# Merge: where and when the gated sum is split into its high and low part

**Trace summary.** The page is one execution under the profiler, slowest core; times in us unless marked ns, Lnnn a source line. Parts: engine busy times, 40 slices in busy tenths (PEclk is TensorE's granted clock), DMA queues, the critical chain, the costliest instruction groups (busy, mean ns, idle before and its releaser), DMA issues.

```text
span 2576.5 us, 29488 instructions
## 1 busy us (share of the span) xinstructions
PE 2418.9 (94%) x12182; PEld 1916.9 (74%) x12182; DVE 1451.8 (56%) x1842; ACT 685.5 (27%) x851; POOL 888.5 (34%) x414
## 2 busy tenths in 40 slices
PE   5999998999999799979999988999999888999998
PEld 2776775777777588758888866888888666888887
DVE  3122224677777510666665568888843127888833
ACT  3122112333332322122222221322222231322211
POOL 3422221111110244334444434444444322444443
PEclk8999999999999799879999999999999998999999
DMA  5333432111110243223333323333332321333331
GB/s 209 123 105 104 120 99 69 44 39 43 42 44 8 67 122 97 79 65 97 94 106 101 86 63 89 95 95 96 104 101 65 110 70 42 97 99 98 105 100 57
DMA packets 412021, 222.28 MB, mean 86 GB/s; under 512 B 33823, under 2 KB 409458, under 8 KB 410610
## 3 DMA queue, kind: packets, MB, share of 16 engines
q1 hardware_dynamic: 387394, 208.28, 28.0%
q10 hardware_dynamic: 24496, 12.13, 1.7%
HBM read 214.61 MB, written 5.77 MB: 86 GB/s over the span
## 4 chain that ended last, share of the span: by engine, by line
PE 58%; DVE 6%; issue 0%; ACT 0%; DMA 0%; POOL 0%; SPq 0%; DVEq 0%; ACTq 0%
PE bank L309 58%; DVE ev_s L2273 0%; PE bank L312 0%; DVE g_c L2083 0%; DVE x_res L2230 0%; DVE od_vn L2424 0%; DMA w_raw<-in_w_in_odd 0%; DVE sq L512 0%; DVE ev_z L2240 0%; DVE sq L508 0%; DVE od_low L2428 0%; DVE sq L1980 0%; DVE od_vn L2420 0%; DVE ev_s L2244 0%; DVE ev_low L2285 0%
## 5 line engine op out<-in xcount | busy, mean ns | idle before, releaser
L305 POOL TENSOR_TENSOR w_low<-w_raw,w_high 128x1024 fp32r<-128x1024 f32 (+1 forms) x331 | 847.9, 2563 | 1555.9 <-ACT w_high L298 1555.7
L309 PE MATMUL bank<-h_high,w_high 128*128 128x512 f32 x2008 | 811.4, 404 | 50.3 <-DVE h_low L519 20.4
L309 PE MATMUL bank<-h_low,w_high 128*128 128x512 f32 x2008 | 791.5, 394 | 0.0
L298 ACT CAST w_high<-w_raw 128x1024 fp32r<-128x1024 f32 (+1 forms) x331 | 358.6, 1085 | 950.4 <-PE bank L309 919.0
L309 PE MATMUL bank<-h_high,w_low 128*128 128x512 f32 x2008 | 511.8, 395 | 0.0
L309 PEld LDWEIGHTS bank<-h_high,w_high 128*128 128x128 f32 x2008 | 382.0, 190 | 165.3 <-issue 52.5
L309 PEld LDWEIGHTS bank<-h_low,w_high 128*128 128x128 f32 x2008 | 383.1, 191 | 78.0 <-issue 3.2
L309 PEld LDWEIGHTS bank<-h_high,w_low 128*128 128x128 f32 x2008 | 379.2, 190 | 83.1 <-issue 3.4
L309 PE MATMUL bank<-g_high,w_high 128*128 128x512 f32 x352 | 137.9, 392 | 2.3 <-ACT g_c L2062 2.3
L309 PE MATMUL bank<-g_low,w_high 128*128 128x512 f32 x352 | 137.9, 392 | 0.0
L1959 DVE TENSOR_TENSOR x_res<-bank,x_res 128x512 f32<-128x512 f32 x32 | 22.1, 692 | 166.7 <-PE bank L309 166.7
(11 more groups left out here) (361 smaller groups left out, 3016.7 us busy)
## 6 DMA issues: line engine op xcount, KB each, us to landing
w_raw<-in_w_in SPq DMA_DIRECT2D x58, 512.0 KB, 4.7
w_raw<-in_w_up SPq DMA_DIRECT2D x44, 512.0 KB, 3.8
w_raw<-in_w_ffn_gate SPq DMA_DIRECT2D x44, 512.0 KB, 3.7
w_raw<-in_w_ffn_up SPq DMA_DIRECT2D x44, 512.0 KB, 3.8
w_raw<-in_w_ffn_down SPq DMA_DIRECT2D x32, 704.0 KB, 4.5
w_raw<-in_w_ada SPq DMA_DIRECT2D x32, 512.0 KB, 3.8
w_raw<-in_w_down SPq DMA_DIRECT2D x16, 704.0 KB, 4.6
w_raw<-in_w_in ACTq DMA_DIRECT2D x21, 512.0 KB, 4.0
```

The costliest lines, as they stand in the source:

```text
L298: self.A.copy(self.w_high[:, u % SPLIT_SLOTS, 0:k * P], self.raw_of(key)[:, 0:k * P]).then_inc(*self.S.rounded(*key))
L305: self.G.tensor_tensor(self.w_low[:, slot, 0:k * P], self.raw_of(key)[:, 0:k * P], self.w_high[:, slot, 0:k * P].bitcast(F32), ALU.subtrac ...
L309: return self.T.matmul(out, lhsT, rhs, start=start, stop=stop, skip_group_check=True)
```

**Old kernel.**

| what | value |
| --- | --- |
| median of 3 runs | 2577.37 us (2576.75 to 2586.04) |
| profiled execution: its time | 2577.73 us |
| profiled execution: its span | 2576.5 us |
| TensorE matmul busy | 2418.9 us (94%) |
| VectorE busy | 1451.8 us (56%) |
| GpSimd busy | 888.5 us (34%) |
| ScalarE busy | 685.5 us (27%) |
| granted TensorE clock, 1034 to 1046 us | 0.88 |
| granted TensorE clock, 1046 to 1060 us | 0.61 |
| granted TensorE clock, 1060 to 1080 us | 1.00 |

**Computes.**

```python
x = x + gt1 * ((g_att * y_att + g_rwkv * y_rwkv) @ w_o[l])
```

**Change tried.** The seven tiles `both[0]` to `both[6]` are rounded by ScalarE (`sum_high`) once the second product of block 7 is done, which is the last that reads h, and ahead of the rounding of the first `wo` unit; VectorE makes their low parts (`sum_low`) ahead of block 7's two multiplications. Tile 7 follows when its sum is there, again rounded by ScalarE. The copies of VectorE and its wait for all of TensorE's merge products are gone.

```diff
@@ merge_act, block DT - 1, j == 3 @@
+                    A.wait_ge(*S_.product.at("merge", n, 1))
+                    for k in range(n):
+                        self.sum_high(k)
                     self.round_unit(("wo", 0, 0))
...
         self.end("act", "merge")
+        self.sum_high(DT - 1)
@@ merge_dve @@
         for n in range(DT):
+            for k in range(n) if n == DT - 1 else ():
+                self.sum_low(k)
...
-        self.meet("dve", "merge", ("pe",))
-        for k in range(DT):
-            V.wait_ge(*self.own("dve"))
-            V.tensor_copy(self.h_high[:, k, :], self.both[:, k, :]).then_inc(*S_.dve_merge())
-            V.wait_ge(*self.own("dve"))
-            V.tensor_tensor(self.h_low[:, k, :], self.both[:, k, :], self.h_high[:, k, :].bitcast(F32),
-                            ALU.subtract).then_inc(*S_.dve_merge("parts", k))
+        self.sum_low(DT - 1)
         self.end("dve", "merge")
+
+    def sum_high(self, k):
+
+        self.A.wait_ge(*self.S.dve_merge.at("both", k))
+        self.A.copy(self.h_high[:, k, :], self.both[:, k, :]).then_inc(*self.S.gate_open("sum", k))
+
+    def sum_low(self, k):
+        self.V.wait_ge(*self.S.gate_open.at("sum", k))
+        self.V.tensor_tensor(self.h_low[:, k, :], self.both[:, k, :], self.h_high[:, k, :].bitcast(F32),
+                             ALU.subtract).then_inc(*self.S.dve_merge("parts", k))
```

**Predicted.** TensorE was taken to bound the kernel on both sides of the boundary, where it stalls; 2577.4 us minus the 11.9 us stall gave 2565.5 us, range 2562.5 to 2569.5.

**Outcome.** Change in run time: -0.28%.

The changed kernel takes 2573.48 us (median of 14 runs, 2569.22 to 2577.79); the kernel before, run beside it, 2579.75 us (14 runs, 2576.75 to 2586.15). The ratio is 0.9972, 95% interval 0.9962 to 0.9982: faster by 0.28%, about 7 us (6.3 us by the medians), where 11.9 us were forecast.

The account below looks back on a forecast made before the run.

Parts of the forecast that it names:

- The size of the stall, 11.9 us, which the change could give back: Between block 7's last merge product and wo: second wo product starts at 1045.29 instead of 1057.23, giving back 11.9 us.
- ScalarE's seven copies fit in ahead of `wo`: Before wo: seven copies of 0.62 us end near 1037.9, first wo unit's rounding about 1039.0, just before TensorE wants it.
- the way to end slower: ScalarE's copies take 2.38 us like VectorE's; seven end at 1050.2, total about 2581 us; slower by over 0.5%: chance 0.03.
- VectorE's seven subtractions, at 0.69 us each, end ahead of block 7's last multiplication: In block 7: seven subtractions of 0.69 us trail ScalarE's copies and end near 1038.6, before VectorE's last multiplication.
- The eighth tile's two parts are there when TensorE gets to them: At wo's start: eighth tile's copy and subtraction done at 1042.9 to 1043.0; TensorE comes to it at 1043.0.
- The later stages just move earlier: After the boundary, from wo on: later stages only shift earlier, so the total falls by the 11.9 us.
- within half a per cent: Whole kernel: time changes by no more than 0.5%, chance 0.80; the forecast itself was 0.46% less.

Follow-up runs that it names:

- the four variants: Changed kernel with: both GpSimd operations cut to 8 columns, ratio 0.9948; only wo's first cut, 0.9958; VectorE's order undone, 0.9965; first wo unit lowered twice, 0.9989.

**Why the prediction was wrong.**

The main cause of the outcome: the change takes the serial splitting of the sum out of TensorE's way (from block 7's last merge product to wo's second product 15.29 us instead of 22.80), but VectorE's seven subtractions, moved to where GpSimd makes the low parts of the weights, are held by it twice, and that costs 4.4 us of the possible 11.9. With those two GpSimd operations cut to 8 of 1024 columns (the rest of these low parts is left out), and nothing else changed, no subtraction took over 0.69 us, that stretch took 10.90 us, and the ratio to the kernel before was 0.9948 (0.9934 to 0.9962) instead of 0.9972 (0.9962 to 0.9982).

Point by point:

- **The size of the stall, 11.9 us, which the change could give back: right.** Two products at full pace were forecast as 10.86 us; with the holds taken away they took 10.90.
- **ScalarE's seven copies fit in ahead of `wo`: right.** Seven were put at 0.62 us each, 4.3 us; they took 3.74 us in all, and wo's first unit was rounded at 1044.88, ahead of TensorE's start at 1046.62. What was named as the way to end slower, ScalarE's copies at 2.38 us each, did not happen.
- **VectorE's seven subtractions, at 0.69 us each, end ahead of block 7's last multiplication: this step failed.** They took 8.30 us: five at 0.68 us, one of 2.48 and one of 2.88 us, these two held by GpSimd. The forecast let them end with the copies, after some 4.5 us; seven of 0.69 us make 4.8, a slip that would still have fitted. They ended at 1049.14, and the last multiplication, whose product was there near 1046.8, ended at 1050.33.
- **The eighth tile's two parts are there when TensorE gets to them, so that the stall and its slow clock go: fell with it.** TensorE sat idle for 2.51 us, and the ten matmuls after that wait ran at a granted clock of 0.57 and took 3.98 us, 1.7 more than at full pace.
- **The later stages just move earlier: right as far as the scatter lets it be seen.** From wo's second product to the end it is 2576.5 - 1057.23 = 1519.3 us before and 2576.6 - 1056.47 = 1520.1 us after; over the traces of these two kernels and of the four variants it lies between 1518.1 and 1521.9 us.
- **The time, 2565.5 us in 2562.5 to 2569.5, against 2573.48.** Of the 8.0 us, 4.4 are the holds, by one trace. Another 2.4 come from the kernel before: its median was 2577.37 us in three runs and is 2579.75 in 14. The remaining 1.2 us are not assigned. The range had no room for a term of the sum that fails. That the gain stayed within half a per cent, as was held likely, does not speak for the mechanism: the whole stall is only 0.46% of the time.

Could it have been seen? The 0.69 us was read from eight subtractions that started from 1044.0 on, when GpSimd was idle (its operation had ended at 1043.68). The warning stood in the same trace twice. VectorE's first copy of the sum, SBUF to SBUF, took 2.38 us and its seven successors 0.43, and the long one ended 0.29 us after GpSimd did. That long copy was used to price a fear for ScalarE, an engine that showed no such row, and not asked why it was long. And in `wo`, right behind the boundary, VectorE's addition of two SBUF tiles took 2.77 us in seven blocks, each time beside a GpSimd weight subtraction, and 0.69 us in the eighth, where GpSimd was idle: the price of a hold for an operation of the subtraction's kind. A duration that is worth a sentence is worth a look at what else ran beside it.

What would get the rest back was not tried with all work kept: the low parts of the two weight units are needed, and where GpSimd could make them without meeting the subtractions stays open.

**What to carry to other kernels.**

Take a duration for moved work from rows where the same engines are busy beside it as at the new place, and look at the maximum of a group, not only at its middle: 679 ns in the median and 2882 at the most was a wait here, not a slow instruction, for with GpSimd's work beside it cut the most was 694. VectorE work with both inputs in SBUF, moved to fill idle time, should be laid against GpSimd's timeline first; an operation that reads PSUM passed beside GpSimd at its usual 0.69 us, while a copy from SBUF to SBUF took 2.38 instead of 0.43. And where a few microseconds are at stake in a kernel that scatters by nine, measure between two fixed instructions in the trace.

**What was not expected of the hardware.**

GpSimd seems to be held as well, by the shorter operations of VectorE: in `wo` of the changed kernel seven weight subtractions that began 0.3 to 0.4 us before VectorE was through with one of its 0.69 us operations, `sq<-x_res`, took 2.55 to 2.62 us, where 2.41 us were taken at 1040.36, with VectorE idle. No run changed this.

Most of the scatter of the whole time lies upstream of the change. Block 7's last merge product, with nearly the same program ahead of it, began between 1034.43 and 1042.86 us in the traces of the two kernels and the four variants. In the profiled executions of before and after, the 7.5 us gained at the boundary were cancelled by a later start of 6.75 us and 0.8 us lost behind it, and their spans are 2576.5 and 2576.6 us. The window of 450 to 500 us, of the kernel before and then of the one after, shows one place where they part:

```profile
450.00:500.00 50.00, 46.90 (x304) 35.05 (x304) 31.70 (x61) 19.70 (x29) 8.36 (x4) 0.97 0.22 51
```

```profile
450.00:500.00 50.00, 48.17 (x256) 35.73 (x254) 28.69 (x55) 18.36 (x27) 7.10 (x3) 0.85 0.18 43
```

At a granted clock of 0.85 instead of 0.97 the trace has 256 matmuls instead of 304 in that window. Why the clock differs there stays open.
